# One masked copy per scan level, probability scaling and forget gates moved to ScalarE, routes that read scores in place

## The chip, the cores and the metric

The kernel runs on 1 core of one Trainium2 chip. The metric is device time in microseconds (us) of one execution; the time before is the median of 3 runs, 2515.48 us (2515.2 to 2519.99). Engines: PE = TensorE, DVE = VectorE, ACT = ScalarE, POOL = GpSimd, SP = SyncE.

## The reference

One layer of a diffusion backbone, computed for 128 context tokens (tile 0) and 512 latent tokens (tiles 1 to 4), all in fp32:

```python
h = rmsnorm(x, g1) * (1 + sc1) + sh1
aq, ai, aff, afb, ag, bq, bk, bv, ga, gb = split_columns(h @ w_in)
# mixer A, per direction (forward and backward):
f = lbh + (1.0 - lbh) * sigmoid(af)        # forget gate
k, logf = 1.0 - f, log(f)
o_a = rmsnorm_heads(scan(q, k_f, i, logf_f) + flip(scan(flip(q), ...))) * silu(ag)
# mixer B:
p = softmax(concat([s_loc, s_ctx, sink]))   # 8 heads per tile
o_b = p[..., :3 * 128] @ v_window + p[..., 3 * 128:] @ v_context
y = (sigmoid(ga) * (o_a @ w_oa) + sigmoid(gb) * (o_b @ w_ob)) @ w_out
x = x + gt1 * y
x = x + gt2 * peer(rmsnorm(x, g2) * (1 + sc2) + sh2)
# peer: per token and head, top 16 of 128 + 128 keys -> 16 experts;
# sum over experts of softmax(score) * gelu(u . x) * v
```

The score matrix of the scan within a tile has entry (s, t) = sum over k of q_t k_s times the decay between s and t: forward for s < t, backward for s > t.

## The kernel before, in words

The engines run five instruction streams that meet at semaphores; helper `step` makes an engine wait for its own instruction's end before the next. Stages, by the trace's time: modulation vectors and tile 0's layer up to its expert queries (0 to about 325 us), the latent input products ("win", to about 529 us), scan and attention of tiles 1 to 4 ("merged", 529 to 880 us), output mix (to 1060 us), two stages of expert queries, and from about 1500 us loops over the expert slots of tiles 1 to 4.

**Scan levels.** A tile has 4 heads of 128 tokens. Its masked scores are built in 7 levels: at level l, tokens that differ in bit l (with equal higher bits) meet. DVE keeps the forward side and POOL the backward side: `half_update(d, l, ...)` multiplies half of the queries, half of the keys and the block totals by decays (three instructions, line 1598 on DVE, 1283 on POOL). PE then makes two groups per level, `("lvl", u, l, 0)` forward and `("lvl", u, l, 1)` backward, each with 4 matmuls 128x128 into a PSUM bank of its own. `take` (line 1606) on DVE copies each group into the score tile `HSS` under a mask (`copy_predicated`). `take(("diag", u), 14)` starts it.

**Attention beats.** Between levels `attention_beat(n, ...)` runs one head: PE makes scores (`("sc", n)`); DVE's `row_max` adds the band mask, takes the maximum (line 1678) and forms the shift (line 1681, signals `sm_ready`); ACT takes the exponential with its sum and that of the sink (lines 1117, 1118, signals `p_ready`); DVE's `norm` of the previous head adds the two sums, takes the reciprocal and multiplies the probabilities (lines 1691 to 1693, signals `pn_ready`). PE transposes the probabilities of head n - 3 (`pT`), ACT copies them out of PSUM (line 1124), PE multiplies those of head n - 4 with the values.

**Expert slots beside it.** Tile 0's 128 expert slots and 64 of tile 1 run beside these stages (`Beside`). POOL gathers 128 rows of 8 KB (line 1241) into one of four buffers; DVE takes the dot product (line 1440) and, one slot later, adds the weighted second half to `PACC` (line 1469); ACT makes the weight (lines 982, 988). `SLOT_AT` gives each slot a place in the list of PSUM groups (`NAMES`), from shares per kind of group in `STAGES`; each engine runs a slot when it comes to a group behind that place, POOL three slots ahead. The routing of later slots (`route_parts`, top-16 by max, index and replace) is cut into 12 parts, run with the slots. Part 0 copies 256 scores to `RS` (line 1378).

**Forget gates.** ACT writes sigmoids of `W_FF` and `W_FB` (line 1196, eight 128x512 tiles for the latents); DVE's `forget` (line 1581) turns them into gates in place. In `levels` line 1606 takes tiles with `MK`, 15 masks loaded as fp32 (line 589) and cast to bytes (line 1575).

Of the kernel before, what the change touches and what calls it, by code (L numbers as in the profile page):

```python
# [30 lines left out]
U8 = mybir.dt.uint8  # L31
# [51 lines left out]
          ("merged", 40, {"diag": 1.0, "lvl": 1.0, "kT": 1.0, "dS": 1.0, "oA": 1.0, "qkT": 1.0, "sc": 1.0, "pT": 1.0,  # L83
# [56 lines left out]
def plan_groups():  # L140
# [101 lines left out]
    def settle(at):  # L242
# [5 lines left out]
        if nxt[0] == "lvl" and nxt[3] == 0:  # L248
            return at + 1
# [21 lines left out]
def build(nc, x_prompt, x_sample, cols, rows, normf_rows, brow, consts, masks, sel, cond_rows, ada_slabs, col_slabs, in_slabs, o_slabs,  # L271
          out_slabs, pq_slabs, uv, state, ckT, cv, y_prompt, y_sample, new_state, new_k, new_v):
    with ExitStack() as ctx:
# [34 lines left out]
        MK = sb("MK", [P, 15, P], U8)  # L308
# [21 lines left out]
        MK4 = view(AB, 4096, 15, P)  # L330
# [96 lines left out]
        def psum(name):  # L427
# [19 lines left out]
        hg_ready = [sem("hgf_ready"), sem("hgb_ready")]  # L447
        hs_ready, kT_ready, st_ready = sem("hs_ready"), sem("kT_ready"), sem("st_ready")
# [3 lines left out]
                                                            sem("pT_ready"), sem("ob_ready"))  # L452
        pn_ready, oT_ready, sig2_ready, m_ready = sem("pn_ready"), sem("oT_ready"), sem("sig2_ready"), sem("m_ready")
# [16 lines left out]
        class Steps:  # L470
# [5 lines left out]
            def __call__(self, ins, *signals):  # L476
# [3 lines left out]
                for x in signals:  # L480
                    self.eng.sem_inc(x, 1)  # L481

# [118 lines left out]
        def _(pe):  # L601
# [116 lines left out]
            def levels(u, beat, piece):  # L718
# [251 lines left out]
        def _(act):  # L970
# [115 lines left out]
            def tail(v, i):  # L1086
# [3 lines left out]
                if i == 2:  # L1090
                    if 0 < v < NT - 1:
                        beside.before(("lvl", v + 1, i + 1, 1))
# [17 lines left out]
            def attention_beat(n, lo_, hi_):  # L1110
                if n < hi_:
# [6 lines left out]
                    step(A(ast[:, 120 + n:121 + n], sink[:, h:h + 1], ACT.Exp, bias=ast[:, 40 + n:41 + n]), p_ready)  # L1118
                turned = n - lag_of(lo_)
# [110 lines left out]
        def _(pool):  # L1230
# [54 lines left out]
            def scan(u):  # L1285
# [55 lines left out]
        def _(dve):  # L1341
# [3 lines left out]
            def route_parts(j, par, sc, at):  # L1345
# [29 lines left out]
                def part(i):  # L1375
                    n[0] = ROUTE_N[i]
                    if i == 0:
                        r(V.tensor_copy(RS, sc[:, bass.ds(at, 2 * NKEYS)]))
                    l = i // 2
                    if i in (0, 2):  # L1380
                        top8(RV[:, l, :], RI[:, l * TOPK:(l + 1) * TOPK], RS[:, l * NKEYS:(l + 1) * NKEYS],
# [195 lines left out]
            def forget(d, latent):  # L1577
                dve.wait_ge(sig_ready, 8 * latent + 4 * d + 4)
                for h in range(HA):
                    part = FU(d, 1 + h) if latent else FU(d, 0)[:, h * P:(h + 1) * P]  # L1580
                    step(V.tensor_scalar(part, part, LB[:, d, 1, h:h + 1], LB[:, d, 0, h:h + 1], ALU.mult, ALU.add))
                dve.sem_inc(f_ready, 1)

            for d in range(2):
                forget(d, 0)
# [28 lines left out]
            def levels(u, beat, piece):  # L1614
# [6 lines left out]
                take(("diag", u), 14)  # L1621
                for l in range(LEVELS):
                    group(("lvl", u, l, 0))
# [3 lines left out]
                    take(("lvl", u, l, 0), l)  # L1627
                    take(("lvl", u, l, 1), 7 + l)
# [45 lines left out]
            def row_max(n):  # L1674
                t, h = HEADS[n]
                lo, hi = score_span(t)
                ps = group(("sc", n))
                step(V.tensor_tensor_reduce(out=probs(n)[:, lo:hi], in0=ps[:, lo:hi], in1=mbias[:, lo:hi],
                                            scale=1.0, scalar=NEG, op0=ALU.add, op1=ALU.max,
                                            accum_out=ast[:, n:n + 1]), *freed(("sc", n)))  # L1680
# [3 lines left out]
            def norm(n):  # L1684

                t = HEADS[n][0]
                lo, hi = score_span(t)
                p = probs(n)[:, lo:hi]
# [267 lines left out]
```

## Time and profile before

| | |
|---|---|
| time, median of 3 runs | 2515.48 us |
| profiled execution: its time / its span | 2519.1 us / 2516.9 us |
| busy: PE / DVE / ACT / POOL | 2025.0 / 1757.2 / 976.9 / 945.0 us |
| mean granted PE clock | 0.919 |
| moved by DMA | 805.53 MB, mean 320 GB/s |

The shares over the whole span mix stages with different limits, so the stretches are read apart. The granted clock is in parts of 2.4 GHz; 1.2 GHz is its lower level. A matmul in fp32 shows as two records, each with its weight load (PEld). In timeline rows, "[0.98 <-POOLq L1298]" after a row is the idle time before it and what ended it.

### The profile page before, as it was taken

How to read it: one execution, taken by the hardware profiler on the slowest of the kernel's cores; microseconds unless marked ns; L12 is line 12 of the kernel's file. 1: busy time of each engine (PE TensorE's matmuls, PEld its weight loads, DVE VectorE, ACT ScalarE, POOL GpSimd, SP SyncE). 2: the span in 40 equal slices, each digit the busy share in tenths (PEclk: the TensorE clock that was granted, in tenths of full speed). 3: DMA queues.
4: the chain of work that ended last, by engine and by line, in shares of the span. 5: the costliest groups of instructions: out<-in, count | busy, mean ns of one | idle time of the engine just before them, and what ended most of it. 6: DMA issues, size and time to landing. Idle time of an engine off the chain costs nothing. (4 is left out here: it accounts for less than half of the span.)

```text
span 2516.9 us, 27358 instructions
## 1 busy us (share of the span) xinstructions
PE 2025.0 (80%) x6925; PEld 1124.5 (45%) x6925; DVE 1757.2 (70%) x3969; ACT 976.9 (39%) x2481; POOL 945.0 (38%) x774
## 2 busy tenths in 40 slices
PE   6978898956777689989698777787868788787876
PEld 2577845845665544477454222232223222232322
DVE  2732278888887867767787777777777777777774
ACT  1402144233445435312433443444444444344443
POOL 0020022223232312202233554565646565456654
PEclk9998999977777799989899998999999999999999
DMA  8844678853333379869698999999999999999997
GB/s 318 287 161 157 223 288 323 321 194 118 117 117 118 118 269 341 317 251 396 259 381 327 421 421 374 422 422 422 421 407 409 422 422 421 412 411 422 422 421 330
DMA packets 113299, 805.53 MB, mean 320 GB/s; under 512 B 12596, under 2 KB 14006, under 8 KB 17046
## 3 DMA queue, kind: packets, MB, share of 16 engines
q0 software_dynamic: 93760, 680.96, 67.8%
q1 hardware_dynamic: 17704, 118.17, 12.9%
q10 hardware_dynamic: 1712, 4.98, 0.5%
q8 instruction: 50, 0.82, 0.1%
q14 instruction: 73, 0.60, 0.1%
HBM read 800.79 MB, written 3.28 MB: 319 GB/s over the span
## 5 line engine op out<-in xcount | busy, mean ns | idle before, releaser
L1241 POOL DMA_INDIRECT RG<-in_uv,idxs x264 | 362.3, 1372 | 575.0 <-DVE PACC L1469 328.1
L982 ACT ACTIVATE agel<-apre 128x1 f32<-128x1 f32 x640 | 129.1, 202 | 939.0 <-DVE apre L1440 934.9
L624 PE MATMUL pl<-RG,BP 128*128 128x512 f32 x576 | 298.0, 643 | 104.8 <-ACT BP L998 103.6
L624 PE MATMUL pl<-RING,BP 128*128 128x512 f32 x576 | 280.7, 620 | 61.0 <-ACT BP L998 60.2
L1440 DVE CUSTOM_DVE_ANT_0 R<-RG,AB 128x1024 f32<-128x1024 f32 x201 | 246.8, 1230 | 101.9 <-DMA RG<-in_uv,idxs 83.2
L1241 POOL DMA_INDIRECT RING<-in_uv,idxs x168 | 241.8, 1439 | 160.7 <-PE pl L624 75.4
L1440 DVE CUSTOM_DVE_ANT_0 R<-RING,AB 128x1024 f32<-128x1024 f32 x168 | 205.9, 1226 | 96.1 <-DMA RING<-in_uv,idxs 79.1
L649 PE MATMUL pa<-HL,RING 128*128 128x512 f32 (+2 forms) x800 | 243.7, 462 | 1.8 <-issue 0.9
L624 PEld LDWEIGHTS pl<-RG,BP 128*128 128x128 f32 x576 | 101.0, 194 | 293.1 <-ACT BP L998 217.5
L998 ACT ACTIVATE BP<-CT,wexp 128x128 f32<-128x128 f32 x480 | 192.7, 401 | 54.5 <-PE pl L624 17.8
L624 PEld LDWEIGHTS pl<-RING,BP 128*128 128x128 f32 x576 | 104.4, 194 | 232.2 <-ACT BP L998 139.7
L988 ACT ACTIVATE wexp<-agel,gws 128x1 f32<-128x1 f32 x640 | 188.8, 295 | 22.1
L1241 POOL DMA_INDIRECT EB<-in_uv,idxs x88 | 118.9, 1351 | 195.4 <-DVE PACC L1469 144.5
L649 PEld LDWEIGHTS pa<-HL,RING 128*128 128x128 f32 x800 | 135.1, 196 | 102.6 <-issue 71.8
L1440 DVE CUSTOM_DVE_ANT_0 R<-RG,BP 128x1024 f32<-128x1024 f32 x96 | 118.0, 1230 | 38.6 <-DMA RG<-in_uv,idxs 20.9
L982 ACT ACT_TABLE_LOAD x101 | 129.6, 1283 | 13.5 <-ACT RING L1124 5.6
L1469 DVE SCALAR_TENSOR_TENSOR PACC<-RG,wexp,PACC 128x1024 f32<-128x1024 f32 x96 | 124.0, 1292 | 5.1 <-ACT wexp L988 5.0
L1440 DVE CUSTOM_DVE_ANT_0 R<-EB,AB 128x1024 f32<-128x1024 f32 x67 | 82.4, 1230 | 59.5 <-DMA EB<-in_uv,idxs 58.2
L624 PE MATMUL pl<-HL,BP 128*128 128x512 f32 x192 | 94.8, 616 | 23.8 <-ACT BP L998 23.8
L624 PE MATMUL pl<-EB,BP 128*128 128x512 f32 x192 | 100.7, 650 | 11.2 <-ACT BP L998 11.2
L649 PE MATMUL pa<-RING,AB 128*128 128x256 f32 (+2 forms) x378 | 96.5, 411 | 13.9 <-DVEq L481 12.9
L1241 POOL DMA_INDIRECT HL<-in_uv,idxs x56 | 71.9, 1285 | 54.6 <-PE pl L624 24.7
(322 smaller groups left out, 3369.6 us busy)
## 6 DMA issues: line engine op xcount, KB each, us to landing
RING<-in_in_slabs SPq DMA_DIRECT2D x42, 1024.0 KB, 5.8
RING<-in_pq_slabs SPq DMA_DIRECT2D x24, 1152.0 KB, 5.7
RING<-in_ada_slabs SPq DMA_DIRECT2D x16, 1024.0 KB, 5.1
RING<-in_out_slabs SPq DMA_DIRECT2D x12, 1024.0 KB, 6.2
RG<-in_col_slabs POOLq DMA_DIRECT2D x8, 1024.0 KB, 7.0
RING<-in_o_slabs SPq DMA_DIRECT2D x8, 1024.0 KB, 6.0
RG<-in_uv,idxs POOLq DMA_INDIRECT x297, 12.3
RING<-in_uv,idxs POOLq DMA_INDIRECT x168, 14.5
```

Source lines behind the costliest of these rows:

```text
L624: last = nc.tensor.matmul(acc[:, c * 512:(c + 1) * 512], DG[:, k % 2, :], bufs[k % len(bufs)][:, D + c * 512:D + (c + 1) * 512], start=Fal ...
L649: return nc.tensor.matmul(out, l, r, start=s, stop=e)
L982: A(agel[:, par, k:k + 1], apre[:, par, k:k + 1], ACT.Gelu).then_inc(gel_done, 1)
L988: A(wexp[:, par, k:k + 1], agel[:, par, k:k + 1], ACT.Copy, scale=gws[:, par, k:k + 1]).then_inc(w_done, 1)
L998: A(DG[:, i % 2, :], ident, ACT.Copy, scale=wexp[:, par, k:k + 1]).then_inc(dg_done, 1)
L1241: nc.gpsimd.indirect_dma_start(out=bufs[b], out_offset=None, in_=uv, in_offset=bass.IndirectOffsetOnAxis(ap=idxs[:, par, k:k + 1], axis=0) ...
L1440: V.tensor_tensor_reduce(out=SCR[k % 2], in0=buf[:, 0:D], in1=hc, scale=1.0, scalar=0.0, op0=ALU.mult, op1=ALU.add, accum_out=apre[:, par, ...
L1469: V.scalar_tensor_tensor(acc, (GC[i % NGC] if t else GA[n % NGA])[:, D:2 * D], wexp[:, n // TOPK % 2, n % TOPK:n % TOPK + 1], acc, ALU.mul ...
```

## The change

1. `lvl` groups of both directions become one: PE writes the forward product only to the columns with bit l set and the backward product only to those with bit l clear, 64 columns each, of the same PSUM bank. DVE copies once per level, with a mask of both directions (8 masks in place of 15). PE signals `lvl_read` after the forward half, and DVE's `half_update` waits for that.
2. ACT scales the latent probabilities, two heads behind its exponential, and signals `pn_ready`; DVE keeps sum and reciprocal. For tile 0 DVE still scales.
3. `row_max` is split: the maximum is issued without a wait for its end (`begin`), the previous head's sum and reciprocal follow, then the shift.
4. ACT turns the latent sigmoids into gates right behind each.
5. Routes with a static score address read the scores where they lie.
6. A slot's place that fell between two `lvl` groups of a level, or at the first of them, is now at the merged group.

```diff
@@ plan_groups, levels
-            names.extend(("lvl", u, l, d) for d in range(2))
+            names.append(("lvl", u, l))
@@ PE, levels
                 for l in range(LEVELS):
+                    ps = start(("lvl", u, l))
+
+                    def half(x, d):
+                        return x.rearrange("p (n a c) -> p n a c", a=2, c=1 << l)[:, :, 1 - d]
+
                     for d in range(2):
                         pe.wait_ge(hg_ready[d], (LEVELS + 1) * u + l + 1)
-                        ps = start(("lvl", u, l, d))
                         for b in range(4):
-                            last = mm(ps[:, bl[b]], HK[d][:, bl[b]], hq[d][:, bl[b]])
-                        finish(("lvl", u, l, d), last)
+                            last = mm(half(ps[:, bl[b]], d), HK[d][:, bl[b]], half(hq[d][:, bl[b]], d))
+                        if d == 0:
+                            last.then_inc(lvl_read, 1)
+                    finish(("lvl", u, l), last)
@@ ACT, attention_beat
+                if lo_ and lo_ <= n - 2 < hi_:
+                    lo, hi = score_span(HEADS[n - 2][0])
+                    p = probs(n - 2)[:, lo:hi]
+                    act.wait_ge(rc_ready, n - 2 - lo_ + 1)
+                    step(A(p, p, ACT.Copy, scale=ast[:, 80 + n - 2:81 + n - 2]), pn_ready)
@@ ACT, latent sigmoids
+                    if wc != W_Q:
+                        d = WIN_T.index(wc) - 1
+                        step(A(dst(1 + m), dst(1 + m), ACT.Identity, scale=LB[:, d, 1, m:m + 1], bias=LB[:, d, 0, m:m + 1]),
+                             *[f_ready] * (m == 3))
@@ POOL, scan
-                    beside.before(("lvl", u, l, 1))
-                    wait_full(pool, ("lvl", u, l, 1))
+                    beside.before(("lvl", u, l))
+                    wait_full(pool, ("lvl", u, l))
@@ DVE, route_parts, part 0
-                    if i == 0:
+                    rs = sc[:, at:at + 2 * NKEYS] if isinstance(at, int) else RS
+                    if i == 0 and isinstance(at, int):
+                        n[0] += 1
+                        dve.sem_inc(route_step, 1)
+                    elif i == 0:
                         r(V.tensor_copy(RS, sc[:, bass.ds(at, 2 * NKEYS)]))
@@ DVE, levels
-                take(("diag", u), 14)
+                take(("diag", u), LEVELS)
                 for l in range(LEVELS):
-                    group(("lvl", u, l, 0))
+                    beside.before(("lvl", u, l))
+                    dve.wait_ge(lvl_read, LEVELS * u + l + 1)
                     for ins in half_update(0, l, mul, u):
                         step(ins)
                     dve.sem_inc(hg_ready[0], 1)
-                    take(("lvl", u, l, 0), l)
-                    take(("lvl", u, l, 1), 7 + l)
+                    take(("lvl", u, l), l)
@@ DVE, attention_beat
                 if n < hi:
                     row_max(n)
                 if lo <= n - 1 < hi:
+                    total_of(n - 1)
+                if n < hi:
+                    shift_of(n)
+                if not lo and n - 1 < hi and n:
                     norm(n - 1)
@@ DVE, ahead of the rotary step
-            for d in range(2):
-                beside.before(("winT", WIN_T[1 + d], 3))
-                forget(d, 1)
```

The masks (`shape_constants`) shrink to `same & ((s >> l) % 2 != (t >> l) % 2)` per level and the identity; `STAGES` gives a merged `lvl` group the share 2.0 in place of 1.0.

**DVE, tile 1, level 5 and its beat** (`HG` holds queries, keys and totals of the forward side, then the score tile; `pl` and `pa` are PSUM; `RING` the probabilities; `ast` the per-head columns). Before:

```order
L1598 TENSOR_TENSOR HG<-HG 128x8x32 [waits dve_step,full6]
L1598 TENSOR_TENSOR HG<-HG 128x8x32 [waits dve_step]
L1598 TENSOR_TENSOR HG<-HG 128x8 [waits dve_step]
L1606 COPY_PREDICATED HG<-MK,pl 128x512 [waits dve_step,full6]
L1606 COPY_PREDICATED HG<-MK,pl 128x512 [waits dve_step,full7]
L1678 ISA RING,ast<-pa,CT 128x512 [waits dve_step,full0]
L1678 ISA ast 128x1
L1681 TENSOR_SCALAR ast<-ast 128x1 [waits dve_step]
L1691 TENSOR_TENSOR ast<-ast 128x1 [waits dve_step,p_ready]
L1692 RECIPROCAL ast<-ast 128x1 [waits dve_step]
L1693 TENSOR_SCALAR RING<-RING,ast 128x512 [waits dve_step]
```

One of the two masked copies and the last row are gone, and the shift comes behind the sum and the reciprocal. Now:

```order
L1620 TENSOR_TENSOR HG<-HG 128x8x32 [waits dve_step,lvl_read]
L1620 TENSOR_TENSOR HG<-HG 128x8x32 [waits dve_step]
L1620 TENSOR_TENSOR HG<-HG 128x8 [waits dve_step]
L1628 COPY_PREDICATED HG<-MK,pa 128x512 [waits dve_step,full2]
L1699 ISA RING,ast<-pl,CT 128x512 [waits dve_step,full6]
L1699 ISA ast 128x1
L1714 TENSOR_TENSOR ast<-ast 128x1 [waits p_ready]
L1718 RECIPROCAL ast<-ast 128x1 [waits dve_step]
L1708 TENSOR_SCALAR ast<-ast 128x1 [waits dve_step]
```

The one masked copy now waits for the product of both directions; the update waits for PE's read alone.

**POOL, tile 4, the last two levels of the backward side** (`AB` the queries, `HG` keys and totals, `CO` the block totals; line 1241 is a gather of an expert slot). Before:

```order
L1283 TENSOR_TENSOR AB<-AB,HG 128x8x32 [waits pool_step,full7]
L1283 TENSOR_TENSOR HG<-HG 128x8x32 [waits pool_step]
L1283 TENSOR_TENSOR HG<-HG 128x8 [waits pool_step]
L1241 DMA EB<-in_uv,idxs 128x2048 [waits pool_step,v_done]
L1283 TENSOR_TENSOR AB<-AB,HG 128x4x64 [waits full3]
L1283 TENSOR_TENSOR HG<-HG 128x4x64 [waits pool_step]
L1283 TENSOR_TENSOR CO<-HG 128x4 [waits pool_step]
```

The gather, which waits for DVE's `v_done`, has moved behind the last update. Now:

```order
L1304 TENSOR_TENSOR AB<-AB,HG 128x8x32 [waits full2]
L1304 TENSOR_TENSOR HG<-HG 128x8x32 [waits pool_step]
L1304 TENSOR_TENSOR HG<-HG 128x8 [waits pool_step]
L1304 TENSOR_TENSOR AB<-AB,HG 128x4x64 [waits pool_step,full0]
L1304 TENSOR_TENSOR HG<-HG 128x4x64 [waits pool_step]
L1304 TENSOR_TENSOR CO<-HG 128x4 [waits pool_step]
L1262 DMA EB<-in_uv,idxs 128x2048 [waits pool_step,v_done]
```

The update of a level no longer stands behind a gather whose slot runs on DVE in that same level.

## Rows read from the trace of the kernel before

**Rows 1.** Windows: busy time of each engine in stages win, merged and mix.
```profile
core 0: us, PE busy (x) PEld busy (x) DVE busy (x) ACT busy (x) POOL busy (x), PEclk, DMA share, GB/s
385.00:529.00 144.00, 120.33 (x500) 96.42 (x499) 123.15 (x233) 47.10 (x121) 39.13 (x36) 0.92 0.82 301
529.00:880.00 351.00, 242.39 (x1265) 205.72 (x1264) 286.76 (x606) 164.03 (x292) 101.34 (x131) 0.73 0.36 124
900.00:1060.00 160.00, 160.00 (x374) 71.20 (x373) 116.99 (x179) 74.83 (x136) 42.48 (x39) 0.99 0.90 336
```

**Rows 2.** Lines, DVE, 529 to 880 us: busy us, mean ns | idle before, releaser.
```profile
L1606 DVE COPY_PREDICATED HG<-MK,pa 128x512 f32<-128x512 uint8 x19 | 13.9, 729 | 3.7 <-PE pa L649 1.4
L1693 DVE TENSOR_SCALAR RING<-RING,ast 128x512 f32<-128x512 f32 (+1 forms) x24 | 13.6, 568 | 0.8
L1681 DVE TENSOR_SCALAR ast<-ast 128x1 f32<-128x1 f32 x32 | 6.9, 214 | 8.2 <-DVE ast L1678 8.2
L1691 DVE TENSOR_TENSOR ast<-ast 128x1 f32<-128x1 f32 x32 | 6.2, 195 | 4.8 <-DVE ast L1681 0.3
L1693 DVE TENSOR_SCALAR SM<-SM,ast 128x512 f32<-128x512 f32 (+1 forms) x8 | 4.2, 520 | 0.3
```

**Rows 3.** Timeline, tile 0's levels: start us, us, engine, line [idle before <-releaser].
```profile
176.22 1.61 DVE L1606 COPY_PREDICATED HG<-MK,pa 128x512 f32<-128x512 uint8 x2
177.98 1.14 DVE L1598 TENSOR_TENSOR HG<-HG 128x256 f32<-128x256 f32 x3
178.64 2.05 PE L649 MATMUL pa<-HG 128*128 128x128 f32 x16 [0.98 <-POOLq L1298]
```

**Rows 4.** Timeline, DVE, beats of tiles 1 and 2.
```profile
610.06 0.49 DVE L1693 TENSOR_SCALAR RING<-RING,ast 128x512 f32<-128x512 f32 x1
610.70 0.43 DVE L1611 TENSOR_SCALAR HG<-AB 128x512 f32<-128x512 f32 x1
...
620.12 1.23 DVE L1440 CUSTOM_DVE_ANT_0 R<-RG,BP 128x1024 f32<-128x1024 f32 x1 [0.26 <-DVE AB L1606]
622.47 0.29 DVE L1378 COPY BP<-R 128x256 f32<-128x256 f32 x1
...
628.34 0.82 DVE L1678 CUSTOM_DVE_ANT_0 RING<-pa,CT 128x640 f32<-128x640 f32 x1 [0.19 <-DVE AB L1606]
```

**Rows 5.** Lines, ACT, 529 to 880 us.
```profile
L1118 ACT ACTIVATE ast<-RW,ast 128x1 f32<-128x1 f32 x32 | 9.4, 295 | 1.0
L1117 ACT ACTIVATE RING<-RING,ast 128x512 f32<-128x512 f32 x12 | 8.7, 722 | 23.8 <-DVEq L481 23.7
```

**Rows 6.** Timeline, PE, tile 2: transposes and one direction of a level, twice each.
```profile
608.64 1.08 PE L652 MATMUL pa<-CT,RING 128*128 128x128 f32 x4 [0.32 <-ACTq L481]
613.06 0.66 PE L652 MATMUL pa<-CT,RING 128*128 128x128 f32 x4
617.45 1.06 PE L649 MATMUL pl<-AB,HG 128*128 128x128 f32 x8
628.36 2.04 PE L649 MATMUL pl<-AB,HG 128*128 128x128 f32 x8 [6.64 <-DVEq L481]
```

**Rows 7.** Timeline at the end of merged: POOL, PE, DVE.
```profile
873.84 0.98 POOL L1241 DMA_INDIRECT EB<-in_uv,idxs  x1 [8.90 <-DVE PACC L1469]
878.42 1.94 PE L652 MATMUL pa<-CT,HG 128*128 128x128 f32 x8 [7.72 <-issue]
883.66 0.69 DVE L1697 COPY AB<-po 128x512 f32<-128x512 f32 x1 [5.45 <-PE po L649]
```

**Rows 8.** Timeline, PE behind the mask load; DVE in win; PE at its end.
```profile
115.60 14.56 PE L649 MATMUL pa<-EB,RING 128*128 128x128 f32 x128 [0.99 <-DMA RING<-in_in_slabs]
393.11 2.31 DVE L1581 TENSOR_SCALAR AB<-AB,LB 128x512 f32<-128x512 f32 x4 [1.43 <-ACTq L481]
405.30 1.22 DVE L1440 CUSTOM_DVE_ANT_0 R<-RG,BP 128x1024 f32<-128x1024 f32 x1 [1.43 <-DMA RG<-in_uv,idxs]
522.33 1.08 PE L652 MATMUL pa<-CT,AB 128*128 128x128 f32 x4 [11.24 <-ACTq L481]
```

More of the change, by code:

```diff
@@ L82 @@
 STAGES = (("win", 46, {"winT": 6.0, "win": 3.0}),
-          ("merged", 40, {"diag": 1.0, "lvl": 1.0, "kT": 1.0, "dS": 1.0, "oA": 1.0, "qkT": 1.0, "sc": 1.0, "pT": 1.0,
+          ("merged", 40, {"diag": 1.0, "lvl": 2.0, "kT": 1.0, "dS": 1.0, "oA": 1.0, "qkT": 1.0, "sc": 1.0, "pT": 1.0,
                           "oB": 1.0}),
@@ L247, in settle @@
         nxt = names[at + 1]
-        if nxt[0] == "lvl" and nxt[3] == 0:
+        if nxt[0] == "lvl":
             return at + 1
@@ L481, in __call__, with begin @@
                     self.eng.sem_inc(x, 1)
+            def begin(self, ins):
+                self.n += 1
+                ins.then_inc(self.s, 1)
         class Beside:
@@ L1091, in tail @@
                     if 0 < v < NT - 1:
-                        beside.before(("lvl", v + 1, i + 1, 1))
+                        beside.before(("lvl", v + 1, i + 1))
                     act.wait_ge(ossq_ready, v + 1)
@@ L1575, in _ @@
             step(V.tensor_copy(MK[:], MK4), mk_ready)
-            def forget(d, latent):
-                dve.wait_ge(sig_ready, 8 * latent + 4 * d + 4)
+            for d in range(2):
+                dve.wait_ge(sig_ready, 4 * d + 4)
                 for h in range(HA):
-                    part = FU(d, 1 + h) if latent else FU(d, 0)[:, h * P:(h + 1) * P]
+                    part = FU(d, 0)[:, h * P:(h + 1) * P]
                     step(V.tensor_scalar(part, part, LB[:, d, 1, h:h + 1], LB[:, d, 0, h:h + 1], ALU.mult, ALU.add))
                 dve.sem_inc(f_ready, 1)
-            for d in range(2):
-                forget(d, 0)
             dve.wait_ge(q_ready, 4)
@@ L1674, in row_max, with shift_of, total_of @@
             def row_max(n):
-                t, h = HEADS[n]
-                lo, hi = score_span(t)
+                lo, hi = score_span(HEADS[n][0])
                 ps = group(("sc", n))
-                step(V.tensor_tensor_reduce(out=probs(n)[:, lo:hi], in0=ps[:, lo:hi], in1=mbias[:, lo:hi],
-                                            scale=1.0, scalar=NEG, op0=ALU.add, op1=ALU.max,
-                                            accum_out=ast[:, n:n + 1]), *freed(("sc", n)))
+                step.begin(V.tensor_tensor_reduce(out=probs(n)[:, lo:hi], in0=ps[:, lo:hi], in1=mbias[:, lo:hi],
+                                                  scale=1.0, scalar=NEG, op0=ALU.add, op1=ALU.max,
+                                                  accum_out=ast[:, n:n + 1]))
+            def shift_of(n):
+                h = HEADS[n][1]
+                dve.wait_ge(dve_step, step.n)
+                for x in freed(("sc", n)):
+                    dve.sem_inc(x, 1)
                 step(V.tensor_scalar(ast[:, 40 + n:41 + n], ast[:, n:n + 1], -SCALE, ast[:, 160 + h:161 + h],
                                      ALU.mult, ALU.min), sm_ready)
[L1684 to L1688, printed above, removed]
+            def total_of(n):
                 total = ast[:, 80 + n:81 + n]
@@ L1691, in norm @@
                 step(V.tensor_tensor(total, total, ast[:, 120 + n:121 + n], ALU.add))
-                step(V.reciprocal(total, total))
-                step(V.tensor_scalar(p, p, total, None, ALU.mult), pn_ready)
+                if n < HB:
+                    step(V.reciprocal(total, total))
+                else:
+                    step(V.reciprocal(total, total), rc_ready)
+            def norm(n):
+                lo, hi = score_span(HEADS[n][0])
+                p = probs(n)[:, lo:hi]
+                step(V.tensor_scalar(p, p, ast[:, 80 + n:81 + n], None, ALU.mult), pn_ready)
             def out_b(t):
@@ L1803, in _ @@
             beside.open(0)
-            for d in range(2):
-                beside.before(("winT", WIN_T[1 + d], 3))
-                forget(d, 1)
             dve.wait_ge(rot_in, 16)
@@ L1834, in _ @@
             beside.before(("qkT", 1))
+            dve.wait_ge(f_ready, 4)
             dve.wait_ge(q_ready, 8)
@@ L1893, in shape_constants @@
     consts = np.concatenate([ident, mbias, iota, lay(cos), lay(sin)], axis=1)
-    masks = np.zeros((P, 15, P), f)
+    masks = np.zeros((P, LEVELS + 1, P), f)
     s, t = i[:, None], i[None, :]
@@ L1897, in shape_constants @@
         same = (s >> (l + 1)) == (t >> (l + 1))
-        masks[:, l] = same & ((s >> l) % 2 == 0) & ((t >> l) % 2 == 1)
-        masks[:, 7 + l] = same & ((s >> l) % 2 == 1) & ((t >> l) % 2 == 0)
-    masks[:, 14] = s == t
+        masks[:, l] = same & ((s >> l) % 2 != (t >> l) % 2)
+    masks[:, LEVELS] = s == t
     sel = np.zeros((2, 2, P), f)
```

8 lines of the change are left out of this document (5 added, 3 removed).

## The prediction

> **What bounds the kernel now.** I read the windows first, since the page's shares mix stages. In the merged stage (351 us) DVE is busy 286.8 us, PE 242.4, ACT 164.0 and POOL 101.3, and DMA works at 0.36 [rows 1]. A DVE busy 82% could still be waiting for someone at the critical moment, so I looked next at DVE's lines there: the largest wait before a group of them is 8.2 us of the shift for DVE's own maximum, and the masked copies, which read what PE made, waited 1.4 us for PE in the 19 of the first group [rows 2]. PE on the contrary waits for DVE, 6.6 us in one place [rows 6]. So DVE is last there and what leaves it shortens the stage, as long as nobody else becomes late. In win PE is busy 120 of 144 us at a granted clock of 0.92 [rows 1], but at the end it stands idle 11.2 us before it can turn the queries [rows 8]. The release comes from ACT, whose last copies out of PSUM stand behind weights of expert slots, and these follow DVE's dot products. So DVE sets the end of win too. In mix PE is busy all of 160 us [rows 1], at a clock of 0.99: nothing taken from DVE there counts, but mix and what follows begin when merged ends, so a gain in merged is carried through.
>
> **The change, part by part, on DVE in merged.** Four tiles with 7 levels lose a masked copy each: 28 copies. One is 0.73 us of work [rows 2]; two of them back to back take 1.61 us [rows 3], so one costs 0.81 with its issue: 28 x 0.81 = **22.7 us**. The 32 probability scalings are 13.6 + 4.2 = 17.8 us of work [rows 2]; one that starts at 610.06 and works 0.49 us lets the next instruction start at 610.70 [rows 4], so each has 0.15 us behind it: 17.8 + 4.8 = **22.5 us**. The shift's wait for the maximum, 8.2 us over 32 heads [rows 2], is 0.26 us each; two one-column operations now stand there, of which the first works 0.2 us [rows 2], so it is filled: **8.2 us**. Together 53.4 us that DVE no longer spends in merged.
>
> **Where DVE is not last.** Not every beat is DVE's. The slots keep their beats (the list of places gives 38 slots in 36 beats, as before), but six beats with a head have none. There PE's own row decides: after a shift ACT needs 0.72 us for the exponential and 0.30 for the sink [rows 5], now about 0.75 more for the scaling (no row shows it; bounds 0.5, the DVE's own 0.49 to 0.57, and 1.0, exponential and sink together; I take the exponential's 0.72 with a little issue, as it is the same engine, size and kind of scale), then PE transposes (0.66 us, 1.08 at the low clock [rows 6]), multiplies values and makes the first half of the next level. I count these beats at nothing: six times about 1 us, minus 6. After long idle PE comes back at half speed: one direction of a level takes 2.04 us after 6.64 idle against 1.06 [rows 6]. For beats with one slot this costs DVE a little; minus 3. Net **44 us**.
>
> **The half-wide matmuls.** No row shows a matmul that writes every other column. I take for 8 records of 64 columns the 1.06 us of 8 full ones [rows 6]: the weight loads stay and 16 records still come per level. Below, columns alone would give half, 0.53; above, I bound by the low clock's 2.04. At both ends the sum is the same as long as DVE is last: the upper end adds 28 x 2 x 0.98 = 55 us to PE's 242, 297 us, and the stage by my sum is still 303. For the range this bounds nothing; as a rival it does, below. The Trainium skill, page Advanced Engine Details and Errata, section PSUM Cachelines, speaks against this edit: any access to PSUM that is not contiguous slows matmuls significantly, and each two consecutive elements should be contiguous. By it level 0 (single columns, four places in merged) would suffer most and all levels some; it gives no figure. No run here shows it yet.
>
> **Waits and moves.** The masked copy now waits for both directions, behind it on DVE stand slot and maximum. POOL's side is no slower than before: its update of a level used to stand behind a gather that waits for a slot of the same level, and now goes ahead of it. This shows at the end of merged: the gather goes out at 873.84, three updates follow, and PE turns the keys at 878.42 after 7.72 us of idle; DVE later waits 5.45 us for the tail that hangs on it [rows 7]. With the update ahead, the tail's key path starts some 5 us earlier, and DVE's slots then end last: **4 us** (0 to 8). ACT takes 32 scalings of 0.75, 24 us on 164 of 351, hidden in its idle; without that cover each head's probabilities would be late, see the rivals.
>
> **Forget gates, win.** DVE spends 2.31 us on four of the eight, after 1.43 us of waiting for ACT [rows 8], and 0.25 behind it: 4.0 us for the first four, 2.6 for the others without such a wait, 6.6 in all. But soon after it DVE waits 1.43 us for a gather [rows 8], whose issue hangs on slots of DVE's own some time before: part of the gain becomes waiting. I take **4 us** (1 to 7). On ACT the eight go beside PE's products (47 of 144 us busy [rows 1]).
>
> **The rest.** Routes: 3 copies of 0.29 us [rows 4] plus issue lie from the late part of win to the end of merged, **1.3 us**; others lie where gathers or PE are last, nothing. Tile 0's levels: PE is released by POOL [rows 3], and DVE's two copies and three updates take 1.61 + 1.14 = 2.75 us [rows 3] beside it; nothing, at best 3. The mask load shrinks from 15 to 8 masks; PE waited 0.99 us for a weight slab behind it [rows 8]: **0.5** (0 to 1). Tile 0's attention keeps its work.
>
> **Sum.** 44 + 4 + 4 + 1.3 + 0.5 = 54 us (53.8). The profiled execution took 2519.1 us (span 2516.9): 2465.3. It lies 3.6 us above the median of 2515.48, so for the runs I forecast **2461.5 us**.
>
> **Rivals.**
> - *Late probabilities.* pn_ready now follows the exponential of a later head on ACT, where before DVE gave it a beat earlier. Is PE late by 1 us in each of 32 heads beyond the counted ones, 32 us go: about 2494. For it: ACT loads tables between slots and heads, and a slot's weight stands ahead of it. Against: ACT is idle 23.7 us before 12 exponentials [rows 5], two each, waiting for DVE.
> - *PE's clock stays low.* In merged PE's granted clock is 0.73 [rows 1]. Scaled from there, its 242 us would be 242 x 0.73 / 0.5 = 353 us at the lower level all along: the stage would not shrink, and only the 10 us of tail, win, routes and masks are left, 2505. For it: gaps of 6 us before PE [rows 6]. Against: shorter beats mean shorter gaps; it decides only below 242 x 0.73 / 303 = 0.58.
> - *Slower: strided PSUM writes.* If a half record costs k times a full one, PE gains (k - 1) x 28 levels x 16 records x 0.13 us (1.06 / 8 [rows 6]) / 0.73 = (k - 1) x 81 us of work. From k = 2.5 on (242 + 122 = 364 against 351 + 10) PE is last and the kernel is slower; at k = 3 merged takes 404 us: 2515.5 + 53 - 10 = 2558. The page cited above leans this way. Against: the columns come in pairs or longer runs in six of seven levels.
> - *No change.* DVE's place is taken at once by the chain of update, PE and POOL, and merged stays within a few us: 2505 to 2515. For it: tile 0, where POOL is already last [rows 3]. Against: there DVE has 2.75 us of work in a level, in merged a beat takes 351 / 36 = 9.75 us and DVE is busy 8 of them [rows 1].
>
> **How the numbers follow.** Forecast 0.77, late probabilities 0.08, low clock 0.05, no change 0.05, slower 0.05. What a measurement of this kernel tells from no change is about 0.2%, 5 us. Faster: 0.77 + 0.08 + 0.05 = 0.90; same 0.05; slower 0.05. Range: the low end takes all ceilings (53.4 in merged, 8 tail, 7 win, 3 tile 0, 2.3 routes, 1 masks = 75): 2440. The high end reaches to the late probabilities, 2494, which also takes in half of merged's gain (27 us less: 2488).
>
> **What would show it.** In the changed profile: merged 351 to about 303 us, DVE busy there about 286.8 - 20.4 - 17.8 = 249 us; PE's idle between levels shorter, its clock above 0.73; one masked copy of 0.73 us per level; scalings of about 0.75 us on ACT; PE turning the keys of tile 4 right behind the last level. If 16 records of a level take over 4 us at the full clock, the strided rival is right; if DVE waits for PE before its updates, one of the others is.

## The result, and the profile after

| | before | after |
|---|---|---|
| median of 7 runs each | 2516.78 us | 2501.86 us |
| ratio, 95% interval | | 0.9942 [0.9932, 0.9953] |
| profiled execution: span | 2516.9 us | 2500.2 us |
| mean granted PE clock | 0.919 | 0.911 |

The change is 15 us faster where 54 were forecast; 2501.9 lies outside the range of 2440 to 2494. I first set equal moments of the two traces against each other (after minus before): tile 0's first masked copy -2.2 us, its last maximum +5.6, the first latent maximum -2.4, the last one -28.0, the first expert slot of mix -26.1, the end of tile 3's experts -27.3, of tile 4's -16.7. So up to its last maximum tile 0 loses 8 us, win and its surroundings give 8, merged gives 26, and tile 4's loop, which the change hardly touches, takes 11 back.

The windows after: tile 0's levels, win and merged (the last two against [rows 1]).

```profile
158.00:186.00 28.00, 23.88 (x113) 22.51 (x112) 14.11 (x29) 0.00 (x0) 11.52 (x20) 0.56 0.00 1
385.00:529.00 144.00, 124.32 (x512) 97.90 (x511) 120.13 (x230) 54.89 (x131) 38.55 (x38) 0.94 0.85 312
529.00:853.00 324.00, 243.74 (x1274) 210.11 (x1272) 246.14 (x543) 189.08 (x325) 103.99 (x131) 0.71 0.38 134
```

DVE's busy time in merged fell by 40.6 us (286.8 to 246.1), close to the forecast of 249; the stage fell by less, 27. PE is as busy as before, its clock 0.71 in place of 0.73. Of tile 0's levels the profile of before says:

```profile
158.00:186.00 28.00, 18.61 (x133) 16.76 (x131) 19.27 (x36) 0.28 (x1) 12.44 (x21) 0.94 0.02 7
```

There PE had a granted clock of 0.94, and now 0.56. For merged I use from here on the stretch from the start of the first latent maximum to that of the last (32 heads), which can be read off the timelines of every kernel. Its window before, and then after:

```profile
541.27:861.19 319.92, 221.58 (x1151) 186.99 (x1152) 262.70 (x564) 148.32 (x263) 88.85 (x118) 0.74 0.34 117
```

```profile
538.85:833.16 294.31, 223.03 (x1163) 191.94 (x1162) 225.78 (x506) 172.76 (x293) 92.35 (x118) 0.71 0.37 127
```

319.9 to 294.3 us. DVE's busy time falls by 36.9, its idle time grows by 11.3. The lines of DVE (529 to 853 us) show which idle time, against [rows 2]:

```profile
L1628 DVE COPY_PREDICATED AB<-MK,pa 128x512 f32<-128x512 uint8 x16 | 11.7, 732 | 9.2 <-PE pa L655 7.6
L1620 DVE TENSOR_TENSOR HG<-HG 128x256 f32<-128x256 f32 (+5 forms) x56 | 22.7, 406 | 8.1 <-PE pa L655 5.6 <-DVE AB L1728 0.2
L1620 DVE TENSOR_TENSOR AB<-AB,HG 128x256 f32<-128x256 f32 x12 | 6.4, 534 | 8.8 <-PE pa L655 7.5 <-DVE AB L1728 0.5
L1699 DVE CUSTOM_DVE_ANT_0 RING<-pa,CT 128x640 f32<-128x640 f32 (+1 forms) x7 | 5.4, 767 | 6.1 <-PE pa L655 5.4 <-DVE BP L1421 0.2 <-DVE HG L1628 0.2
L1708 DVE TENSOR_SCALAR ast<-ast 128x1 f32<-128x1 f32 x32 | 6.8, 213 | 11.2 <-DVE ast L1718 10.9 <-DVE ast L1699 0.2
```

Two things are new. Copies and updates wait for PE, where before they hardly did; the maxima, which before already waited in one group (a row that [rows 2] leave out), wait more:

```profile
L1678 DVE CUSTOM_DVE_ANT_0 RING<-pl,CT 128x640 f32<-128x640 f32 (+1 forms) x7 | 5.4, 767 | 5.3 <-PE pl L649 4.4 <-DVE HG L1606 0.5 <-DVE AB L1669 0.3
```

Summed over the stretch's timeline DVE waits 29.7 us for PE, 10.9 before. And the shift (the last row) still waits, 11.2 us, now for the reciprocal; it waited 8.2 for the maximum [rows 2]. PE in turn waits 21.4 us for ACT in the stretch (6.4 before), whose new scaling takes 0.78 us, as forecast (0.75):

```profile
L1135 ACT ACTIVATE RING<-RING,ast 128x512 f32<-128x512 f32 (+1 forms) x24 | 18.6, 775 | 3.0 <-ACT RING L1141 0.3
L1141 ACT ACTIVATE RING<-pa 128x640 f32<-128x640 f32 (+1 forms) x24 | 15.7, 655 | 3.0 <-ACT RING L1135 0.4
```

PE's timeline shows what a half-wide level costs; first tile 0, then level 0 of tile 1 (single columns, every other place), levels 1 and 4 of tile 2, and level 6 of tile 3 (64 columns side by side):

```profile
163.41 3.68 PE L655 MATMUL pa<-HG 128*128 128x64 f32 x16 [1.19 <-POOLq L1319]
167.60 3.68 PE L655 MATMUL pa<-HG 128*128 128x64 f32 x16 [0.51 <-POOLq L1319]
...
534.31 1.90 PE L655 MATMUL pa<-HG 128*128 128x64 f32 x16
...
616.12 2.00 PE L655 MATMUL pa<-AB,HG 128*128 128x64 f32 x16
651.74 3.68 PE L655 MATMUL pa<-AB,HG 128*128 128x64 f32 x16
...
756.78 2.00 PE L655 MATMUL pa<-HG 128*128 128x64 f32 x16
```

16 half-wide records take 1.90 to 2.00 us at the full clock and 3.68 at the lower; 16 full ones took 2.05 in tile 0 [rows 3]. So a record of 64 columns costs what one of 128 does, as I had taken, whether the columns lie in every other place or side by side. The timeline at the end of merged:

```profile
846.34 1.97 PE L658 MATMUL pl<-CT,HG 128*128 128x128 f32 x8
...
853.43 0.60 ACT L1141 ACTIVATE RING<-pa 128x512 f32<-128x512 f32 x1 [0.25 <-ACT HG L1094]
854.26 1.11 PE L655 MATMUL po<-RING,BP 128*64 128x128 f32 x4 [4.26 <-ACTq L483]
856.26 0.69 DVE L1728 COPY AB<-po 128x512 f32<-128x512 f32 x1 [5.08 <-PE po L655]
```

PE turns the keys of tile 4 right behind the last level, without the 7.72 us of [rows 7]. But then it waits 4.26 us for ACT's last copy of turned probabilities, and DVE 5.08 behind it (5.45 before): from the last maximum to mix's first slot 38.0 us, 36.1 before.

Last, DVE's timeline in tile 4's loop over the experts, at its two repeats:

```profile
2245.05 1.23 DVE L1465 CUSTOM_DVE_ANT_0 R<-RING,AB 128x1024 f32<-128x1024 f32 x1 [5.41 <-issue]
2328.40 1.22 DVE L1465 CUSTOM_DVE_ANT_0 R<-RING,AB 128x1024 f32<-128x1024 f32 x1 [5.56 <-issue]
```

"issue" is a wait for nothing that the profile names. The kernel before has none over 2 us there. The queues' table of the page adds one row that differs, before and after:

```profile
q14 instruction: 73, 0.60, 0.1%
```

```profile
q14 instruction: 85, 0.69, 0.1%
```

From 2160 to 2345 us, 4 of these packets before, 13 after.

### The profile page after: what moved, and what is told of

It is laid out like the page before. It is cut to its first block and busy times, and to the rows that moved or that the text cites. A ratio compares the mean times of both kernels' runs of the same rounds, so it can differ in the third digit from the quotient of the medians.

```text
span 2500.2 us, 27289 instructions
## 1 busy us (share of the span) xinstructions
PE 2033.8 (81%) x6925; PEld 1139.4 (46%) x6925; DVE 1700.2 (68%) x3872; ACT 1008.8 (40%) x2521; POOL 926.9 (37%) x774
## 5 line engine op out<-in xcount | busy, mean ns | idle before, releaser
L1262 POOL DMA_INDIRECT RG<-in_uv,idxs x264 | 350.1, 1326 | 541.1 <-DVE PACC L1494 288.2
L1262 POOL DMA_INDIRECT RING<-in_uv,idxs x168 | 235.2, 1400 | 174.1 <-PE pl L630 86.7
L655 PE MATMUL pa<-EB,RING 128*128 128x128 f32 x704 | 86.6, 284 | 0.8 <-DMA RING<-in_pq_slabs 0.8
```

Of the source, the lines that this page charges most:

```text
L655: return nc.tensor.matmul(out, l, r, start=s, stop=e)
L1262: nc.gpsimd.indirect_dma_start(out=bufs[b], out_offset=None, in_=uv, in_offset=bass.IndirectOffsetOnAxis(ap=idxs[:, par, k:k + 1], axis=0) ...
```

## The experiments

The ratios compare with runs of the kernel before on the same chip; the runs were made on four chips. Stretches are read from one profile of each kernel. From the third on, each kernel has as many idle increments on DVE as put tile 4's loop where it lies before; the first two show why.

**Code position.** Edit of `e1_pad`, in the changed kernel (`e2_before_pad`: 14 of them, in the kernel before):

```diff
+            for _ in range(114):
+                dve.sem_inc(pad_sem, 1)
             dve.wait_ge(q_ready, 4)
```

> The changed kernel with 114 increments of a semaphore that nobody reads, put on DVE where it waits for tile 0's queries (about 23 us of idle there), so that the code behind them lies where it lay in the kernel before, counted modulo 128 instructions. Theory 'code position': the two waits of 5.4 and 5.6 us with nothing named that DVE has at the two repeats of tile 4's loop in the changed kernel are instruction loading and go; time 2501.9 - 9 = about 2493, and DVE's unnamed waits of over 3 us behind 1600 us are gone. Rival 'gathers': the waits come from when the gathers land; then the waits stay and the time stays within 2 us of 2501.9.

> The kernel before, with 14 such increments at the same place, so that tile 4's loop begins where it begins in the changed kernel, modulo 128 instructions. Theory 'code position': the kernel before now has the waits too, two of 4 to 6 us at the repeats of tile 4's loop, and takes about 2516.8 + 9 = 2526. Rival 'gathers': within 2 us of 2516.8, no such wait.

Measured: 2494.16 us, ratio 0.9892 [0.9874, 0.9911], without the waits, q14 with 74 packets; and 2528.75 against 2519.22, ratio 1.0034 [1.0017, 1.0051], q14 with 84, and in the kernel before now:

```profile
2270.52 1.23 DVE L1441 CUSTOM_DVE_ANT_0 R<-RING,AB 128x1024 f32<-128x1024 f32 x1 [5.58 <-issue]
2354.94 1.22 DVE L1441 CUSTOM_DVE_ANT_0 R<-RING,AB 128x1024 f32<-128x1024 f32 x1 [5.57 <-issue]
```

So the 11 us in tile 4's loop depend on where the loop begins in DVE's code, which any earlier edit moves, and the packets say that they are loading of instructions at its repeats. The Trainium skill, page Runtime: NRT & Kernel Launch, section Instruction fetch mechanics, says that a taken branch to a target outside the two resident pages forces a load before execution goes on; packets and waits agree. How large such an instruction page is, no run here shows.

**One part undone each.** `e3_dve_norm` takes ACT's scaling out and gives DVE `norm(n - 1)` again behind the shift; `e4_two_copies` makes two `lvl` groups, two copies and 15 masks again.

```diff
@@ e3_dve_norm, DVE
-                if not lo and n - 1 < hi and n:
+                if lo <= n - 1 < hi:
                     norm(n - 1)
@@ e4_two_copies, list of groups and DVE
-            names.append(("lvl", u, l))
+            names.extend(("lvl", u, l, d) for d in range(2))
...
-                    take(("lvl", u, l), l)
+                    take(("lvl", u, l, 0), l)
+                    take(("lvl", u, l, 1), 7 + l)
```

> The changed kernel (DVE's code position as in the kernel before) with the latent probabilities scaled on DVE again, behind the shift, so without part 2; the masked copies, order of sum and shift, gates and routes stay as changed. By the terms of the prediction's sum the merged stage is 22 us longer than in the padded changed kernel (some 346 against 324). Rival 'late probabilities': what DVE gives up, PE loses again, because ACT's copy of the turned probabilities now stands behind the scaling, and PE waits for it; then the stage is at most 8 us longer, and PE's waits for ACT in it fall from 30 to about 6 us.

> The changed kernel (DVE's code position as in the kernel before) with part 1 undone: two groups of 128 columns per level, each in a bank of its own, two masked copies, 15 masks; everything else as changed. By the prediction's sum the merged stage is 22.7 us longer than in the padded changed kernel, 347. Rival 'PE is last': 10 us or less. Of tile 0's levels: if the half-wide products are what holds PE at the lower clock there, the clock is back and the levels from the diagonal product to the turned keys take 27 us as before instead of 31.6; if it is the merged wait, PE is at full clock in neither.

Measured against `e1_pad` (its stretch: 291.9 us; the changed kernel's 294.3, same code, so some 2 us are scatter): without part 2, 2500.09 us and a stretch of 301.8, so scaling on ACT is worth 10 us, not 21 (30 heads of 0.70); DVE waits 14.5 us for PE, not 26.5, and PE 8.6 for ACT, not 18.9. Without part 1, 2503.44 and 308.1: the single copy is worth 16, near its 20 (25 copies of 0.81); DVE's waits for PE stay, 25.8. Both gains lie between what the sum (22) and the rivals (8 and 10) expected. The windows of the stretch, `e1_pad`, `e3_dve_norm`, `e4_two_copies`:

```profile
543.74:835.63 291.89, 218.26 (x1163) 187.97 (x1162) 226.06 (x507) 172.09 (x292) 96.56 (x119) 0.73 0.37 127
541.29:843.09 301.80, 222.44 (x1163) 191.02 (x1162) 243.85 (x537) 149.63 (x263) 89.75 (x119) 0.71 0.36 123
539.08:847.23 308.15, 212.81 (x1150) 180.21 (x1149) 239.34 (x531) 171.88 (x292) 88.45 (x117) 0.76 0.36 123
```

Either edit gives DVE 13 to 18 us more work there; only the one that takes the scaling off ACT brings DVE's waits for PE back to about those of the kernel before (10.9, and 13.7 in `e2_before_pad`). So shorter beats on DVE do not by themselves make PE late. Tile 0's levels in `e4_two_copies`:

```profile
158.00:186.00 28.00, 17.65 (x127) 15.64 (x126) 19.18 (x36) 1.02 (x1) 12.43 (x21) 0.93 0.00 1
```

The clock is 0.93: with full-wide products it is back.

**Order on ACT, order on DVE.** `e5_scale_last` moves the scaling behind the copy of the turned probabilities; `e6_shift_first` puts the shift back behind the maximum.

```diff
@@ e5_scale_last, ACT
-                if lo_ and lo_ <= n - 2 < hi_:
...
                     ps = group(("pT", turned))
                     step(A(PTX[t > 0][:, turned % 2, lo:hi], ps[:, lo:hi], ACT.Copy), *freed(("pT", turned)), pT_ready)
+                if lo_ and lo_ <= n - 2 < hi_:
...
@@ e6_shift_first, DVE
-                if lo <= n - 1 < hi:
-                    total_of(n - 1)
                 if n < hi:
                     shift_of(n)
+                if lo <= n - 1 < hi:
+                    total_of(n - 1)
```

> The padded changed kernel, with two steps of ACT swapped in a latent beat: it copies the turned probabilities out of PSUM first and scales head n - 2 after that. Theory 'late probabilities': the scaling's 0.83 us stands ahead of that copy, the copy frees the one pair of banks that PE turns the next head into, so PE waits; swapped, PE's waits for ACT in the merged stage fall from 32 to under 20 us, DVE's for PE from 33 to under 25, and the stretch from the first latent maximum to the last shrinks from 292 us by 5 to 10. Rival 'DVE is last in a beat': PE's waits shrink, the stretch stays within 2 us.

> The padded changed kernel, with the shift directly behind the maximum again, and the previous head's sum and reciprocal behind the shift (part 3 undone). Theory 'no gap was filled': the shift waited 8.2 us for the maximum in the kernel before and waits 11 us for the reciprocal in the changed one, since each wait for an end on DVE's own semaphore costs the same wherever it stands, while the scores' banks are given back and the exponential starts about 0.5 us later; then undoing it makes the stretch from the first latent maximum to the last 2 to 6 us shorter than 292, and tile 0's eight heads, 12.7 us, come back to 11.6. Theory of the prediction (the two one-column steps fill the gap): undoing it costs 8 us.

Measured: `e5_scale_last` 2496.47 us, stretch 297.4, DVE's waits for PE 30.7, PE's for ACT 20.5 (18.9 in `e1_pad`): a miss, the place in ACT's order is not it. `e6_shift_first` 2489.83, stretch 296.3: neither the gain of 2 to 6 us in merged that was expected nor the loss of 8 by the sum (4 more than `e1_pad` in the stretch, 4 less in the whole time); tile 0's heads take 11.8 us again in place of 12.7. Its line says why the change did not gain the 8.2 us of the sum:

```profile
L1711 DVE TENSOR_SCALAR ast<-ast 128x1 f32<-128x1 f32 x32 | 6.9, 214 | 8.2 <-DVE ast L1702 8.2
```

8.2 for the maximum, 11.2 for the reciprocal: as the helper is written, an instruction waits for the end of the one just before it, whether it reads its result or not. The shift reads only the maximum; a shift that waits for the maximum alone was not tried.

**The forward product full and contiguous.** `e7_fwd_full`; `e8_comb` joins it with the two edits above.

```diff
-    last = mm(half(ps[:, bl[b]], d), HK[d][:, bl[b]], half(hq[d][:, bl[b]], d))
+    last = (mm(half(ps[:, bl[b]], d), HK[d][:, bl[b]], half(hq[d][:, bl[b]], d)) if d else
+            mm(ps[:, bl[b]], HK[d][:, bl[b]], hq[d][:, bl[b]]))
```

> The padded changed kernel, with the forward product of each level 128 columns wide and contiguous again; the backward product then overwrites its 64 columns, so one bank and one masked copy stay. Theory 'narrow products lower the clock': tile 0's levels ran at a granted clock of 0.56 (0.94 before), with 3.68 us for 16 records against 2.05; with 192 columns per pair of records in place of 128 the clock is back above 0.8 there and the levels take 28 instead of 31.6 us. Rival 'fewer records in flight or longer gaps lower it': 0.56 and 31.6 stay. Rival 'a strided write is what costs': half of the records take 0.13 us and the other half 0.23. In the merged stage the clock goes from 0.71 to 0.73 or more and the stretch between latent maxima from 292 to 285 to 292.

> The three edits together on the padded changed kernel (copy ahead of the scaling on ACT, shift directly behind the maximum, forward product full and contiguous). If all three theories hold, 4 us in tile 0, 1 in its heads and 8 to 15 in the merged stage come off the padded changed kernel's 2494: 2475 to 2482. If DVE is last in a beat, 2487 to 2490.

Measured: 2495.59 and 2491.33 us. Tile 0's levels hold 0.92 and 0.93 of the clock:

```profile
158.00:186.00 28.00, 18.27 (x133) 16.50 (x132) 15.52 (x29) 1.02 (x1) 12.04 (x21) 0.92 0.00 1
```

From its first masked copy to its first maximum tile 0 takes 39.3 us in `e7_fwd_full`, 44.9 in `e1_pad`, 37.9 before. In merged nothing is won (298.9 and 298.5; PE's clock in the stretch is 0.75 in `e7_fwd_full`, 0.73 in `e1_pad`), so neither strided writes nor the clock of the level products hold it. Nor does the whole time fall: all four kernels lie at 0.988 to 0.990 of the kernel before, as `e1_pad` does (0.989).

**Slots spread evenly.** Listing the stretch beat by beat (maximum to maximum), I found beats with 0 to 3 slots: six without any, over in 4.3 us on average, and beats with one at 8.7. Of the 29.7 us in which DVE waits for PE, 23.0 lie in an empty beat or in the two behind one, as here (DVE, behind two beats without a slot):

```profile
606.50 0.82 DVE L1699 CUSTOM_DVE_ANT_0 RING<-pa,CT 128x640 f32<-128x640 f32 x1 [4.67 <-PE pa L655]
...
611.61 0.73 DVE L1628 COPY_PREDICATED AB<-MK,pa 128x512 f32<-128x512 uint8 x1 [3.44 <-PE pa L655]
```

`e9_even` in the changed kernel, `e10_before_even` in the kernel before (there behind `("lvl", u, i, 1)`); `e11_even_comb` adds the orders of `e5_scale_last` and `e6_shift_first` and, for tile 0 alone, the full forward product.

```diff
+    def spot(u, i):
+        if i < LEVELS:
+            return names.index(("lvl", u, i))
+        return names.index(("kT", u)) if i == LEVELS else names.index(("sc", beat_of(u, i))) - 1
+
+    even = [spot(u, i) for u in range(1, NT - 1) for i in range(BEATS)]
+    even += [spot(NT - 1, i) for i in (0, 1, 2, 3, 4, 4, 5, 5, 6, 6)] + [names.index(("kT", NT - 1)) - 1]
+    slot_at[48:86] = even
```

> The padded changed kernel, with the slots 48 to 85 of the merged stage placed by hand: one in each beat, three beats of tile 4 with two, in place of the shares, by which one beat has three, nine or more have two and six have none. Theory 'short beats': a beat without a slot is over on DVE in 3.5 to 5 us, PE needs about 8 for each, falls behind there and lets DVE wait in the beats after it (33 us in the stage, against 13 in the kernel before); with a slot in each beat these waits fall under 12 us and the stretch from the first latent maximum to the last from 292 to about 275; in all 2494 to about 2478. Rival 'PE is last everywhere' (its clock is 0.71 in the stage): the waits are spread over all beats, and the stretch stays above 288.

> The kernel before with the same places for the slots 48 to 85. DVE waited for PE only 13 us in the stage there, so both theories expect little: its stretch between latent maxima goes from 320 to 312 to 320. What the pair tells: by 'short beats' the change is worth 36 to 44 us in this stretch once the slots are even, near the 44 of the prediction's sum; by 'PE is last everywhere' 25 to 30, as with the uneven slots.

> The padded changed kernel with even slots, the shift directly behind the maximum, ACT's copy ahead of its scaling, and tile 0's forward products full and contiguous (the other tiles' as changed). From the even version's about 2478 another 5 us in tile 0's levels, 1 in its heads and 0 to 5 in the merged stage go: 2468 to 2474 by 'short beats'; 2485 to 2490 by 'PE is last everywhere'.

Measured: `e9_even` 2475.78 us, ratio 0.9821 [0.9802, 0.9840], the version that beats both; `e10_before_even` 2513.31, 0.9965 [0.9951, 0.9979]; `e11_even_comb` 2478.99. The windows of the stretch, `e9_even` and `e10_before_even`:

```profile
540.70:810.05 269.35, 214.03 (x1147) 183.33 (x1145) 214.11 (x483) 182.31 (x292) 88.16 (x114) 0.73 0.36 122
```

```profile
545.96:845.95 299.99, 209.92 (x1144) 179.43 (x1144) 253.25 (x539) 159.90 (x263) 84.60 (x114) 0.77 0.33 110
```

Both fall, 291.9 (`e1_pad`) to 269.4 and 319.9 to 300.0, but these stretches hold unequal work: 36 slots before, 32 with even places, as one slot now comes before the first maximum and three come behind the last. Mix's first slot (number 86, counted from 0) has the same place in all four kernels. Here it is in the kernel before, `e1_pad`, `e10_before_even` and `e9_even`:

```profile
897.29 1.23 DVE L1440 CUSTOM_DVE_ANT_0 R<-RG,BP 128x1024 f32<-128x1024 f32 x1 [0.36 <-DVE AB L1669]
873.60 1.22 DVE L1466 CUSTOM_DVE_ANT_0 R<-RG,BP 128x1024 f32<-128x1024 f32 x1 [0.36 <-DVE AB L1694]
893.44 1.23 DVE L1449 CUSTOM_DVE_ANT_0 R<-RG,BP 128x1024 f32<-128x1024 f32 x1 [0.36 <-DVE AB L1680]
854.72 1.22 DVE L1474 CUSTOM_DVE_ANT_0 R<-RG,BP 128x1024 f32<-128x1024 f32 x1 [0.36 <-DVE AB L1702]
```

From the first latent maximum to it: 356.0, 329.9, 347.5 and 314.0 us. So even slots give 16 us in the changed kernel and 8.5 in the kernel before; in the whole time 18 to 20 (0.9892 to 0.9821) and 8. I had expected 0 to 8 in the latter. The change itself is worth 26 us up to mix's first slot with uneven slots and 33 with even ones; in the whole time 25 and 37.5.

DVE's waits for PE fall by 10 us in both kernels, to 16.5 in the changed one and to 0.4 in the kernel before, which there is wholly DVE's. So the lateness that the change adds is the same with uneven slots (26.5 against 10.9) and with even ones (16.5 against 0.4): empty beats cost both kernels, and are not what the change made worse. Why the changed kernel gains more from even slots in the whole time stays open. `e11_even_comb` adds nothing, where 4 to 10 us were expected; its tile 0 fell to the lower clock this time:

```profile
158.00:186.00 28.00, 24.73 (x112) 22.80 (x111) 13.96 (x29) 0.00 (x0) 11.22 (x20) 0.56 0.00 1
```

**What still makes PE late.** On `e9_even`: ACT scales one column per head and leaves the others unscaled; PE multiplies one block of values per latent head and leaves the others out; the full forward product again.

```diff
@@ e12_even_noscale
-                    p = probs(n - 2)[:, lo:hi]
+                    p = probs(n - 2)[:, lo:lo + 1]
@@ e13_even_onevalue
-                kb = key_blocks(t)
+                kb = key_blocks(t)[:1] if t else key_blocks(t)
```

> The version with even slots, in which ACT scales one column of each head's latent probabilities (the other columns stay unscaled), so ACT's step takes some 0.3 us in place of 0.83 while every signal stays. If ACT's scaling is what makes PE late (PE waits 52 us for ACT in the stage), DVE's waits for PE fall from 24 to under 12 us and the stretch between latent maxima from 269 to about 260. If PE's own row of work is what is late, both stay within 3 us.

> The version with even slots, in which PE multiplies only the first of four or five blocks of each latent head's probabilities with its values (the other blocks are left out), so some 1.5 to 2 us of PE's 7.2 us per beat go. If PE's own row of work is what DVE waits for, those waits fall from 24 to under 12 us and the stretch from 269 to about 260. If it is ACT's scaling, PE only waits longer for ACT and the stretch stays within 3 us.

> The version with even slots, with the forward product 128 columns wide and contiguous in all tiles. Tile 0's levels: full clock in two of the three kernels with this product so far, the lower level in one; a coin toss here, 4 to 6 us on the start of tile 0's heads. Merged stretch 269, plus or minus 5, as the uneven pair stood (292 and 299). Time 2470 to 2480; the half-wide products cost nothing by being strided if the stretch is not shorter.

Measured: the windows of the stretch, `e12_even_noscale` and `e13_even_onevalue`:

```profile
542.15:806.92 264.77, 208.84 (x1148) 179.25 (x1146) 215.36 (x483) 168.22 (x292) 87.25 (x114) 0.76 0.36 124
```

```profile
544.55:809.32 264.77, 204.11 (x944) 170.40 (x944) 215.53 (x483) 182.41 (x292) 88.83 (x114) 0.67 0.36 124
```

Each shortens the stretch by 4.6 us and DVE's waits for PE from 16.5 to 10.0 and 9.8. So both theories hold by half: PE's row and ACT's scaling both lie on the way to the wait, and taking from either helps the same there. The whole times are 2470.75 and 2477.66 us, the second no better than `e9_even`; in it PE's clock in the stretch is 0.67 in place of 0.73. `e14_even_full`: 2475.03 us, stretch 270.1, tile 0's clock 0.92. That equals `e9_even` within their runs. What is left of the waits with both taken away was not tried.

## Why the prediction was wrong, point by point

- **What bounds the kernel: right in the main.** DVE in merged; in the kernel before with even slots it waits 0.4 us for PE in 300. But with its own slots DVE already waited 10.9 us for PE, 4.4 in one row of maxima that I passed over.
- **What leaves DVE: right for two of three terms.** Copies and scalings come to 25 x 0.81 + 30 x 0.70 = 41 us in the stretch; DVE's time there without its waits for PE went from 309.0 to 264.6 us, 44.4. The third, the shift's wait of 8.2 us, failed: I took two one-column steps as filler, but the shift now waits for the second of them, 11.2 us.
- **ACT's scalings "hidden in its idle": the step that failed**, and with it the minus 9 us of "Where DVE is not last". Measured are 18.8 us more of DVE waiting for PE (10.9 to 29.7). The 24 us of scaling fit into ACT's idle time, but they stand between the exponential and PE's transposes, and PE waits 21.4 us for ACT, 6.4 before. With the scaling back on DVE, DVE waits 14.5 us for PE in place of 26.5; with the second copy back it still waits 25.8. So some 12 of these us came with the scaling, which gave 10 where 22 stood in the sum. This is the mechanism of the rival "late probabilities", given 0.08, at 12 us in place of its 32; that `e1_pad` takes its 2494 us is chance, since other terms failed as well. The remaining 4 to 7 us of new waits no run separates. Empty beats, which I priced at 1 us each, cost both kernels alike.
- **Half-wide matmuls: price right, consequence missed.** 2.00 us for 16. But "at both ends the sum is the same as long as DVE is last" does not hold in tile 0, where no slots run and PE is on the path: the clock fell from 0.94 to 0.56, and first copy to first maximum takes 44.7 us, not 37.9 (44 to 45.4 in the nine kernels at the lower clock, 38 to 41 in the seven at the higher). 1.1 more go to the heads by the new order on DVE. What this costs in the end is open: with the clock back, `e7_fwd_full` and `e14_even_full` are no faster as a whole than `e1_pad` and `e9_even`. By the Trainium skill, page Advanced Engine Details and Errata, section PSUM Cachelines, writes that are not contiguous slow matmuls significantly. Here 16 records of single columns took 1.90 us and 16 of 64 contiguous ones 2.00, both at the full clock: for these products the measurement decides against the page. Level 6 is contiguous, so my "all levels" was wrong too.
- **Tail: right mechanism, no gain.** The keys are turned at once, and the wait for ACT took the place of the wait for POOL: 38.0 us for 36.1, not 4 less.
- **PE's clock: the sign was wrong.** I had expected it above 0.73 in merged; it was 0.71. It decides little there: at 0.75 (`e7_fwd_full`) the stretch is no shorter.
- **Win, forget gates, routes, masks: right within the scatter.** 8.0 us from tile 0's last maximum to the first latent one (5.5 in `e1_pad`), where win and routes had 5.
- **Not in the sum at all:** 10.6 us of instruction loading in tile 4's loop. Without it the change gives 25 us (`e1_pad`), still under half of the forecast.

By the two traces the forecast's 54 thus become 15: 8 are missing from the shift, 10 from PE's lateness in merged, 8 in tile 0, 6 in the tail, 11 in the loop, and some 4 us come back elsewhere.

## What to carry to other kernels

Work that is moved off the busiest engine into another's idle time is free only if nobody waits for its result there: follow the result to whoever needs it next, here from ACT's scaling to PE and back to DVE, and price that path. An engine that is last on average need not be last in each beat: list the beats with what each engine has to do in them. Spreading the filler evenly gave 18 to 20 us in the changed kernel and 8 in the kernel before, beside 25 for the change. And compare kernels with loops only at equal code position, or look for unnamed waits at a loop's repeats first.

## What the runs showed of the hardware

- Where a loop begins in DVE's code decided over two waits of 5.4 to 5.6 us at its repeats, while DMA moved 400 GB/s (mean from 2160 to 2345 us); shifting by 114 idle instructions removed them and 14 in the other kernel brought them.
- PE's granted clock over tile 0's levels (158 to 186 us): in the eight kernels whose products there are 64 columns wide, 0.52 to 0.56; in the four with 128, 0.93 or 0.94; in the four with one of each, 0.92 or 0.93 three times and 0.56 once. What tips the mixed case stays open.
- 16 fp32 records of 64 columns took 1.90 to 2.00 us at the full clock, written to every other column or side by side, and 16 of 128 columns 2.05.
